# Order of TensorE's three expert bodies in a mixture-of-experts loop, and the place of the code behind the loop

## What was changed

TensorE's expert pass calls a new selector. It emits the same three bodies, in the order two, four, one tile, and the test for one tile is the outermost. The selector of all other branches, those nested in the bodies included, stays `by_tiles`. In addition, a directive behind the loop places the next TensorE instruction at a boundary of 256 instruction slots; where more than eight slots of padding are needed, one branch skips them.

```diff
+def one_tile_last(eng, count, body):
+    with eng.If(count > 1):
+        with eng.If(count < 3):
+            body(2)
+        with eng.Else():
+            body(4)
+    with eng.Else():
+        body(1)
...
                         for t in range(n):
                             mm = second_half(t, c, n)
                         mm.then_inc(chunk_done, 1)
-                by_tiles(pe, here, body)
+                one_tile_last(pe, here, body)
...
             with experts(nc, pe) as e:
                 expert(e)
 
+            pe.addr_align(256, 0, max_nops=8)
             pe.wait_ge(banks_out, 8 + 8 * NE)
```

## The computation

```python
def swiglu(x, w_gu, w_down):
    g, u = jnp.split(x @ w_gu, 2, axis=-1)
    return (jax.nn.silu(g) * u) @ w_down

def moe_swiglu(x, w_router, w_gu, w_down):
    logits = jnp.einsum('bsd,de->bse', x, w_router).astype(jnp.float32)
    top_val, top_idx = lax.top_k(logits, TOP_K)          # TOP_K = 2
    gates = jax.nn.softmax(top_val, axis=-1)
    gate_full = jnp.einsum('bsk,bske->bse', gates,
                           jax.nn.one_hot(top_idx, N_EXPERTS, dtype=jnp.float32))
    out = jnp.zeros_like(x)
    for e in range(N_EXPERTS):                           # 8 experts, w_gu[e] 1024 x 1408
        out = out + gate_full[..., e:e + 1] * swiglu(x, w_gu[e], w_down[e])
    return out
```

## Baseline

| | before |
|---|---|
| time, median of 3 runs | 1344.37 us |
| lowest, highest run | 1341.06, 1347.1 us |
| profiled execution, first to last instruction | 1341.6 us (no time of its own is recorded apart from the three runs) |
| PE (matmul) busy | 1276.3 us, 95% of the span |
| PEld (weight load) busy | 1074.2 us, 80% |
| DVE, ACT busy | 649.5 us, 532.8 us |
| chain of waits that ended last | PE 89%, DVE 4%, issue 3%, ACT 3%, DMA 1% |
| mean granted TensorE clock | 0.982 of full speed |

### Its profile

The page is one execution under the profiler, slowest core; times in us unless marked ns, Lnnn a source line. Parts: engine busy times, 40 slices in busy tenths (PEclk is TensorE's granted clock), DMA queues, the critical chain, the costliest instruction groups (busy, mean ns, idle before and its releaser), DMA issues.

```text
span 1341.6 us, 17378 instructions
## 1 busy us (share of the span) xinstructions
PE 1276.3 (95%) x6465; PEld 1074.2 (80%) x6466; DVE 649.5 (48%) x862; ACT 532.8 (40%) x724; POOL 41.9 (3%) x64
## 2 busy tenths in 40 slices
PE   7999999999999999999999999999889899999868
PEld 6889998578888878886777889985879798988657
DVE  5334444633333332234653454445664655567874
ACT  3225442542332231114432233324654545467742
POOL 0000000000000000000000000000110111011000
PEclk9999999999999999999999999999899899999979
DMA  7331112333333343312326643122795785669851
GB/s 190 94 95 58 51 49 65 95 108 94 94 94 94 94 123 89 105 52 78 86 80 93 79 73 54 53 81 67 260 309 166 252 288 174 216 225 365 299 211 58
DMA packets 198951, 174.92 MB, mean 130 GB/s; under 512 B 7344, under 2 KB 179440, under 8 KB 198896
## 3 DMA queue, kind: packets, MB, share of 16 engines
q1 hardware_dynamic: 195008, 160.01, 41.0%
q0 software_dynamic: 3312, 12.06, 2.4%
q10 hardware_dynamic: 576, 2.10, 0.4%
HBM read 164.19 MB, written 9.96 MB: 130 GB/s over the span
## 4 chain that ended last, share of the span: by engine, by line
PE 89%; DVE 4%; issue 3%; ACT 3%; DMA 1%; ACTq 0%; DVEq 0%; POOLq 0%; SPq 0%
PE bank L721 28%; PE bank L722 27%; PE bank L723 27%; PE bank L815 1%; DVE w_lo L1701 1%; PE bank L1085 1%; DMA ring<-moe_w_down 1%; PE bank L1133 1%; DVE x_exact L1819 1%; PE bank L1038 1%; PE bank L904 0%; PE bank L908 0%; PE bank L1221 0%; DVE x_lo L1827 0%; PE bank L1007 0%
## 5 line engine op out<-in xcount | busy, mean ns | idle before, releaser
L1701 DVE TENSOR_TENSOR w_lo<-raw,w_hi 128x1024 fp32r<-128x1024 f32 (+5 forms) x212 | 287.2, 1362 | 194.5 <-ACT w_hi L1252 133.8
L721 PE MATMUL bank<-x_hi,w_hi 128*128 128x512 f32 x672 | 265.2, 395 | 11.3 <-DVE w_lo L1701 4.8
L722 PE MATMUL bank<-x_lo,w_hi 128*128 128x512 f32 x672 | 263.1, 392 | 0.0
L723 PE MATMUL bank<-x_hi,w_lo 128*128 128x512 f32 x672 | 262.9, 391 | 0.0
L1252 ACT CAST w_hi<-raw 128x1024 fp32r<-128x1024 f32 (+3 forms) x133 | 143.1, 1076 | 217.0 <-PE bank L723 217.0
L721 PE MATMUL bank<-w_hi,x_hi 128*128 128x256 f32 (+2 forms) x608 | 190.4, 313 | 12.2 <-issue 8.3
L723 PE MATMUL bank<-w_hi,x_lo 128*128 128x256 f32 (+2 forms) x608 | 187.8, 309 | 0.0
L722 PE MATMUL bank<-w_lo,x_hi 128*128 128x256 f32 (+2 forms) x608 | 187.7, 309 | 0.0
L721 PEld LDWEIGHTS bank<-x_hi,w_hi 128*128 128x128 f32 x672 | 127.0, 189 | 44.0 <-DVE w_lo L1701 6.9
L723 PEld LDWEIGHTS bank<-x_hi,w_lo 128*128 128x128 f32 x672 | 127.1, 189 | 26.7
L722 PEld LDWEIGHTS bank<-x_lo,w_hi 128*128 128x128 f32 x672 | 127.1, 189 | 25.3
(11 more groups left out here) (318 smaller groups left out, 1752.4 us busy)
## 6 DMA issues: line engine op xcount, KB each, us to landing
raw<-moe_w_gu SPq DMA_DIRECT2D x32, 768.0 KB, 5.8
raw<-ffn_w_gu SPq DMA_DIRECT2D x44, 512.0 KB, 3.8
raw<-a_w_qkv SPq DMA_DIRECT2D x24, 512.0 KB, 3.7
raw<-moe_w_down SPq DMA_DIRECT2D x16, 768.0 KB
raw<-ffn_w_down SPq DMA_DIRECT2D x16, 704.0 KB, 4.4
ring<-moe_w_gu SPq DMA_DIRECT2D x16, 640.0 KB
raw<-moe_w_gu SPq DMA_DIRECT2D x16, 640.0 KB, 6.2
raw<-kvf_w SPq DMA_DIRECT2D x16, 512.0 KB, 5.4
```

The source lines that it names most:

```text
L721: pe.matmul(o, s_hi, m_hi, start=start, stop=False, skip_group_check=True)
L722: pe.matmul(o, s_hi, m_lo, start=False, stop=False, skip_group_check=True)
L723: return pe.matmul(o, s_lo, m_hi, start=False, stop=stop, skip_group_check=True)
L1701: return dve.tensor_tensor(dst, a, b, ALU.subtract)
```

## On the chip

The kernel now needs 0.6% more time.

| | before | after |
|---|---|---|
| median of 7 runs each | 1344.37 us | 1351.66 us |
| lowest to highest | 1341.06 to 1349.07 us | 1349.79 to 1356.88 us |
| profiled execution, first to last instruction | 1341.6 us | 1350.0 us (its time 1351.65 us) |

The ratio is 1.006, with a 95% interval of 1.0039 to 1.008: the change makes the kernel about 8 us slower (0.006 x 1344 us).

What follows compares the result with a forecast made beforehand. TensorE was taken to set the pace in the expert loop. Savings of 3.88 + 4.46 + 3.7 for the clock + 2.36 - 1 = 13.4 us, weighed down to 11 us, gave 1333 us, range 1327 to 1343.

Steps and rivals of the forecast that it cites:

- a one-tile body that isn't kept: Expert loop: all five one-tile passes stall about 4 us plus 2 us of clock each, giving 1360 us; slower 0.09.
- TensorE's idle time in the loop goes straight into the end: Expert loop: TensorE is busy nearly throughout and sets the pace, so its idle time adds directly to the kernel's end.
- The gaps without a releaser are code fetches: Hand-overs to experts 1 and 2: gaps of 3.88 and 4.46 us are code fetched on jumps over bodies between.
- The two gaps of the old loop: Ahead of experts 1 and 2: 3.88 and 4.46 us, code fetched at first use and kept afterwards.
- would hide its jump behind its wait for x_lo: Expert 0: the 3.82 us wait for x_lo hides most of the fetch for the jump; 1 us allowed as loss.
- goes on in sequence without a gap: Expert 1: its two-tile body follows the loop's head, so the 3.88 us gap is saved.
- returns to code already fetched: Expert 2: its one-tile body, ahead of the back edge, is already fetched, so the 4.46 us gap is saved.
- Each gap costs a stretch at low clock besides: Behind each loop gap: clock granted at 0.65 and 0.60 for 4.9 us, costing another 1.7 to 2.0 us.
- The 2.36 us gap in the first transposes behind the loop: Behind the loop: with code at a block's start, the fetch falls into the wait for normalised rows, saving 2.36 us.

## Review

### Why the prediction was wrong

The main cause: the new order puts the one-tile body about 1,900 instruction slots behind the loop's head, beyond a four-tile body that never runs, so that TensorE stands idle while code is fetched on jumps, ahead of expert 0 and again after passes of two tiles. With the new order alone the kernel takes 1.0061 of the time before [1.0037, 1.0084], as much as the whole change (1.006); with the new place of the code behind the loop alone it takes 0.9998 [0.9976, 1.0019]; and with the order two, one, four, where a loop of the same length has its two running bodies side by side, it takes 0.9997 [0.998, 1.0014].

The prediction was 1333 us, 11 us faster; it gave a slower kernel a chance of 0.09, with a one-tile body that isn't kept as the strongest way there. That is the way it went, at a smaller price. Point by point:

- **TensorE's idle time in the loop goes straight into the end: right.** The lag behind the old kernel, read where each pass transposes the next tokens, changes in exactly those passes whose gaps changed (by +5.5, -5.5, +2.9 and +4.5 us for experts 0, 1, 2 and 5) and hardly afterwards.
- **The gaps without a releaser are code fetches: borne out.** Instruction packets stand in them or up to 3 us ahead of them, and moving bodies moves them: with the order one, four, two, which makes the two-tile body the far one, the largest gap, 10.79 us, stands ahead of expert 1, which has two tiles. The Trainium skill, "Runtime: NRT & Kernel Launch", section "Instruction fetch mechanics", says that a taken branch to a target outside the current window of two pages forces a fetch before execution goes on. The gaps agree with the stall; the window does not: before the change experts 2 to 7 jump between bodies and the loop's end, blocks apart, for 231 us without one instruction packet, so the measurement decides for more than two blocks.
- **The two gaps of the old loop, ahead of experts 1 and 2, were code fetched at its first use and kept afterwards: wrong for the second.** From expert 1 (two tiles) to expert 2 (one tile) the kernel before went through the loop's end, the head and the one-tile body, and all of that code had run in expert 0's pass (one tile) and right behind it. Still TensorE waited 4.46 us, with an instruction packet at about 1048.3 us, where the gap begins (1048.68 us). So the old loop itself already seems to have waited again for code that had run, after a pass that had fetched new blocks (packets at about 1003, 1024 and 1040 us).
- **Expert 0, whose one-tile body now lies far from the head, would hide its jump behind its wait for x_lo, with 1 us left over: the first step that failed.** TensorE waited 9.80 us there instead of 3.82, so 6.0 us were left over. The fetches run beside the weights (a DMA share of 0.88 from 957 to 968.2 us, 0.99 right behind): the loop's first block comes between 956 and 957 us, the next two packets only between 962 and 966 us, and the matmuls start at 968.27 us. That the weights delay them is read from these times, not tried. With the one-tile body back at the head (order one, four, two) the gap is 3.90 us; with that body off the head and the first block equally early it is 9.70 to 10.17 us in three kernels (the changed one, the one with the new order alone, and the order two, one, four).
- **Expert 1, whose two-tile body now follows the head, goes on in sequence without a gap: right.** Its 3.88 us and the low clock behind them are gone, 5.5 us gained.
- **Expert 2, again of one tile, returns to code already fetched: the second step that failed, and the larger error.** It waits 6.73 us instead of 4.46 (8.64 with the new order alone), and expert 5, the next one-tile expert after two passes of two tiles, waits 2.80 us, where there was nothing. The prediction counted the 4.46 us as saved and put the later passes at nothing. It took what had been fetched once as kept, on the evidence of the later passes before; but those had the running bodies side by side. The price named for the other side, a stall in all five one-tile passes and 1360 us, was too high: experts 6 and 7, which follow a one-tile pass, wait for nothing.
- **Each gap costs a stretch at low clock besides, 1.7 to 2.0 us: right where the gap is new.** The granted clock is 0.64 over the 4.8 us behind expert 5's gap, and 2.80 us of gap made 4.49 us of lag, 1.7 us more. Where a gap was only lengthened, the low stretch was there already and little is added: 0.71 before and 0.64 after over the 7.3 us behind the gap ahead of expert 0, where 5.98 us more of gap made 5.53 us of lag.
- **The 2.36 us gap in the first transposes behind the loop, to be saved by the new place of that code: gone, but worth less.** The eight transposes take 1.94 us without a break. The first gate matmul then waits 0.64 us for the low part of the turned rows, where it had no wait, and over this stretch the lag fell by 0.66 us only. The new place alone moved the time by nothing measurable (0.9998).

The predicted gain of 13.4 us counted 8.3 us as saved on the loop's two gaps and 1 us as lost on the jump. The measured gaps give 3.88 saved ahead of expert 1 and 2.27, 2.80 and 5.98 lost ahead of experts 2, 5 and 0, together 7.2 us lost, close to the 7.4 us of lag that the loop adds.

What is not settled: which block displaces which. A short loop (about 1,070 slots, without the four-tile body) and a long one with neighbouring bodies (two, one, four) fetch nothing after the first passes, while with five blocks between the two bodies there are packets again after a pass of the other; why expert 5's gap is 2.8 us and expert 2's 6.7 was not tried.

### What to carry to other kernels

In a loop with several bodies chosen at run time, put the bodies that really run next to each other and the rarely used one last, and let the first pass go on from the loop's head. The kernel before had just that. Here a body that never ran cost 8 us by lying between two others (1.006 with it there, 0.9997 with it last). Only without it, in the order two, one, was the kernel faster than before, by 0.4% (0.996, 0.9941 to 0.998). An idle stretch with no releaser at a branch is a reason to look at the instruction queue's packets, and "fetched once" is not "kept" until a trace of that very layout shows it.

### What the runs showed of the hardware that was not expected

- A gap with a fetch was longer in the expert loop than behind it. In the kernel before, the gap behind the loop, at a DMA share of 0.12, was 2.36 us; the two in the loop, at shares of 0.84 and 0.86 and with one packet each too, were 3.88 and 4.46 us. Whether the weights' transfers or the code that follows the jump makes the difference was not tried.
- When the loop's first block arrives is not the same in every execution. In two of six profiled executions of loops of changed layout or place (the old order with the new place; two, one without the third body) it came about 5 us later against the token transposes, and the gap ahead of expert 0 was 9.13 us instead of 3.8 to 3.9 and 14.94 us instead of 9.7 to 10.2. The ten runs without the third body fall into two groups, four from 1333.55 to 1336.34 us and six from 1339.23 to 1342.01 us; the profiled one, with the late block, is of the slower group. The single runs of the kernel before spread from 1340.05 to 1349.07 us. Part of both spreads may come from this; that was not tried.
